# Rescheduling the modulation sums and moving a 16 MB buffer clear in a fused two-block kernel

## The chip, the cores and the metric

The kernel runs on one core of one Trainium2 chip. The core has five engines with a queue of instructions each: TensorE (PE in the profile) for matrix products, VectorE (DVE), ScalarE (ACT), GpSimd (POOL), and SyncE (SP), which here only issues transfers. They meet through semaphores. The metric is the device time of one launch in microseconds; the median of three runs is shown. Nothing else runs on the chip.

## The reference, cut to what matters

Two transformer blocks follow each other on 512 tokens of width 2048. The first has sparse attention and a state-space mixer, the second is modulated by a vector `c`, mixes again, and ends in a mixture of experts. The change touches only the modulation vectors and a buffer of the experts:

```python
mod_shared = jax.nn.silu(c) @ w_mod + b_mod            # (1, 6 * 2048); w_mod is 2048 x 12288
mod = (mod_shared + mod_layer[l])[:, None, :]
shift1, scale1, gate1, shift2, scale2, gate2 = jnp.split(mod, N_MOD, axis=-1)
h = rms_norm(x, norm1_g[l]) * (1.0 + scale1) + shift1  # start of the second block
...
ys = lax.map(expert_block, (xs, block_e)).reshape(capacity, d)
picked = ys[slot].reshape(n, TOP_K, d)                 # the two experts' rows of a token
```

## The kernel before

**Projections.** All dense products are cut into 27 chunks, numbered c = 0 to 26 in the order of the work. A chunk is 512 output columns over 16 slices (kt = 0 to 15) of the contraction, 64 matmuls in the program. The profile counts each of these fp32 matmuls twice, so a chunk is 128 there. Chunks 0 to 3 (`xbc`) feed the convolutions; 4 is narrow (`small`); 5 and 6 (`z`) run with the state-space scan woven in between; 7 and 8 are `qi`, 9 and 10 `q`, 11 `kv`, 12 and 13 `za`, and then the attention runs. Chunks 14 to 17 (`out`) end the first block, 18 to 22 start the second. The function `project` writes a chunk into the PSUM banks 0 to 3, one for each of its four tiles; the next chunk can start in a bank only when its reader has freed it. The reader is ACT in the first stage. For the `out` chunks it is DVE, which adds the residual in `work`.

**Stages.** The schedule is written by hand. `STAGES` lists the chunks between barriers: 0 to 13, then (after the attention, which stands between two barriers) 14 to 17, and so on. Each engine has its own function `stage` that goes through the chunks in order. On PE, for a chunk c, that is `project(c)`, then a modulation sum if c is in `MODSUM`, then the transposes `post(c - 1)`. On DVE it is `mod_steps`, what belongs to the scan, `mod_take` if c is in `MODSUM`, then `work(c)`; at c = 9 `work` is followed by `choose`, the search for the 128 best keys.

**Modulation.** The 2048 x 12288 matrix is read in 96 slices of 1 MB, 16 for each of the six vectors. POOL issues the loads (L578) into a ring of two slots, `mring`. DVE multiplies each slice by its value of silu(c) and adds it to `macc` (L1332 for the first slice of a vector, L1337 for the others). That is one step. Slice s may be loaded when step s - 2 is done (`mod_used`), so at most two slices stand ready. When a vector has its 16 steps, PE adds over the partitions (`mod_sum`, L762), and DVE takes the result from the bank (`mod_take`). In both queues these are plain waits: PE waits in `mod_sum` for DVE's sixteenth step, and nothing behind it on PE can run.

```python
MODSUM_AT = {(2, 4): 0, (5, 2): 1, (9, 4): 2, (13, 4): 3, (15, 4): 4}
MODSUM = {18: 5}
MODSTEPS = {0: 8, 1: 8, 2: 8, 3: 8, 8: 8, 11: 8, 12: 8, 13: 8, 14: 8, 15: 8, 16: 8}
SSD_MODSTEPS = 8
```

`MODSUM_AT` gives the place of a sum inside a chunk, as (chunk, slice kt); `MODSUM` gives those that stand behind a chunk; `MODSTEPS` says how many steps DVE makes ahead of a chunk's other work. Eight more are made inside the scan in chunks 5 and 6.

**The clear.** `ys_d` is a buffer in device memory for the experts' rows. Its part from row 1024 on, 16 MB, is set to zero by one transfer that repeats a zeroed row from SBUF. ACT issues it (L1001) near the start, behind the silu of `c`.

**Loads of the projections.** SP issues 1 MB for every four slices kt (L512), into four slots; a slot is loaded again as soon as PE has used it.

Of the kernel before, what the change touches and what calls it, by code (L numbers as in the profile page):

```python
# [11 lines left out]
P = 128  # L12
S = 512
D = 2048
TT = S // P
KD = D // P
BLK = 64
NE, NG, EPG, DE = 32, 4, 8, 256
NBLK = 48
# [78 lines left out]
def program(nc, a, out):  # L98

    ctx = ExitStack()  # L100
    with ctx:
# [229 lines left out]
                return [("T", c, j) for j in range(2)]  # L331
            return []

        MODSUM_AT = {(2, 4): 0, (5, 2): 1, (9, 4): 2, (13, 4): 3, (15, 4): 4}
        MODSUM = {18: 5}
        MODSTEPS = {0: 8, 1: 8, 2: 8, 3: 8, 8: 8, 11: 8, 12: 8, 13: 8, 14: 8, 15: 8, 16: 8}
        SSD_MODSTEPS = 8

        Z_AT = first["z"]
# [19 lines left out]
        def plan_inside(c):  # L359

            for kt in range(KD):
                if (c, kt) in MODSUM_AT:
                    plan_aux(("mod", MODSUM_AT[c, kt]))
                if (c, kt) == KI_AT:
                    plan_aux(("T", first["small"], 0))
                if (c, kt) == CUM_AT:
                    plan_aux("cum")
                if (c, kt) in FRONT_AT:
                    i = FRONT_AT[c, kt]
                    plan(("G", i), 6 + i % 2)  # L370
                    plan(("AC", i), 4)
                if (c, kt) in BACK_AT:
                    i = BACK_AT[c, kt]
                    plan(("Y", i), 5)
                    if i < 12:
                        plan(("ST", i), 6 + i % 2)
                if (c, kt) == GATED_AT:
                    for ct in range(8):
                        plan_aux(("ZT", ct))
# [162 lines left out]
        def _(pool):  # L542
            st = Steps(pool, sem("pool_done"))
            st.do(nc.gpsimd.memset(zidx[:, :], 0))
            st.do(nc.gpsimd.memset(RM[:, 0:D], 0.0), sem("rows_zero"))
            st.settle()
            pool.wait_ge(st.own, 1)
            pool.dma_start(slot_d.rearrange("(p n) o -> p (n o)", p=P), zidx[:, :]).then_inc(sem("idx_cleared"), 16)
            wm = a["w_mod_2"].rearrange("(p k) n -> p k n", k=KD)
            def heads(x):  # L550
# [2 lines left out]
            def per_head(x):  # L553
                return x.unsqueeze(2).to_broadcast([P, 16, 64])

            GROUP_AT = {34: (0, 1), 37: (2,), 41: (3,)}
            for s in range(6 * KD):
                v, kt = divmod(s, KD)
                if s == 34:
                    pool.wait_ge(small_landed, 16 * N_SMALL)  # L560
                    pool.wait_ge(sem("dtA_ready"), 1)
                    pool.wait_ge(sem("cum_exp"), 1)
                if s in GROUP_AT:
                    for c in GROUP_AT[s]:
                        if c >= 2:

                            filled(pool, ("Y", 4 * (c - 1) - 1))
                            filled(pool, ("ST", 4 * (c - 1) - 1))
                        st.do(nc.gpsimd.tensor_tensor(heads(xdt[:, c % 2, :]), heads(xs[:, c, :]), per_head(dt_[:, c, :]), ALU.mult))
                        st.settle()  # L570
                        st.do(nc.gpsimd.tensor_tensor(heads(xdd[:, c % 2, :]), heads(xdt[:, c % 2, :]), per_head(dec[:, c, :]), ALU.mult),
                              sem("xd_ready"))
                        st.do(nc.gpsimd.tensor_tensor(heads(xs[:, c, :]), heads(xs[:, c, :]), per_head(dsk[:, :]), ALU.mult), sem("skip_ready"))
                if s == 0:
                    pool.wait_ge(x_landed, 16 * TT)
                if s >= 2:
                    pool.wait_ge(mod_used, s - 1)
                pool.dma_start(mring[:, s % 2, :], wm[:, kt, v * D:(v + 1) * D]).then_inc(mod_landed[s % 2], 16)  # L578

            pool.wait_ge(mod_used, 6 * KD)  # L580
# [47 lines left out]
        def _(pe):  # L628
# [47 lines left out]

            def beside(c, kt):

                if (c, kt) in MODSUM_AT:
                    mod_sum(MODSUM_AT[c, kt])  # L680
                if (c, kt) == KI_AT:
                    pe.wait_ge(sem("ki_ready"), 1)
                    transposes(("T", first["small"], 0), [TK[:, tt, :] for tt in range(TT)])
                if (c, kt) == CUM_AT:
                    step_sums()
                if (c, kt) in FRONT_AT:
                    ssd_front(FRONT_AT[c, kt])
                if (c, kt) in BACK_AT:
                    ssd_back(BACK_AT[c, kt])
                if (c, kt) == GATED_AT:  # L690
                    for ct in range(8):
                        pe.wait_ge(sem("gated_ready"), 4)
                        transposes(("ZT", ct), [Z[:, tt, ct * P:(ct + 1) * P] for tt in range(TT)])
# [288 lines left out]
        def _(act):  # L982
# [13 lines left out]
                fn(X[:, kt, :], bk[:, :], ACT.Copy, *freed(("xT", kt)))  # L996
            act.wait_ge(small_landed, 16 * N_SMALL)
            fn(csil[:, :], ccol[:, :], ACT.Silu, sem("csil_ready"))
            act.wait_ge(sem("rows_zero"), 1)
            spare = ys_d[16 * BLK:, :].rearrange("(n p) d -> p n d", p=P)  # L1000
            act.dma_start(spare, RM[:, 0:D].unsqueeze(1).to_broadcast([P, (NBLK - 16) * BLK // P, D])).then_inc(sem("ys_cleared"), 16)  # L1001

            def take_post(c):

# [20 lines left out]
            def work(c):  # L1025
                kind = chunks[c][0]
                i = c - first[kind]
                for j in range(4):
                    key = ("P", c, j)
                    if kind == "xbc":  # L1030
                        if j == 0 and c > 0:
                            take_post(c - 1)
                        act.wait_ge(sem("conv_done"), 4 * i + j + 1)
                        dst = SL[:, j, :] if i < 2 else (bfm if i == 2 else cfm)[:, j, :]
                        fn(dst, CV[:, j % 2, :], ACT.Silu, sem("silu_done"))
                    elif kind == "z":
                        if i == 0 and j == 0:

                            act.wait_ge(sem("idx_cleared"), 16)
                            act.wait_ge(sem("ys_cleared"), 16)  # L1040
                        fn(Z[:, j, i * 512:(i + 1) * 512], filled(act, key)[:, :], ACT.Silu, *freed(key))
                    elif kind == "small":
                        fn(SM[:, j, :], filled(act, key)[:, 0:96], ACT.Copy, *freed(key))
                    elif kind in ("q", "kv", "qi"):
                        bk = filled(act, key)
                        if kind == "kv":
                            fn(V[:, j, :], bk[:, 256:512], ACT.Copy)
                        fn(T[:, j, :], bk[:, :], ACT.Copy, *freed(key))
                    elif kind == "za":
                        fn(M[:, 4 * i + j, :], filled(act, key)[:, :], ACT.Silu, *freed(key))  # L1050
                    elif kind in ("va", "ua"):
                        fn((VA if kind == "va" else UA)[:, j, :], filled(act, key)[:, :], ACT.Gelu, *freed(key))
                    elif kind in ("q2", "k2"):
                        bk = filled(act, key)
                        fn(T2[:, j, :], bk[:, :], ACT.Copy)
                        fn(SQ[:, j, :], bk[:, :], ACT.Square, *freed(key))
                    elif kind == "out2":
                        act.wait_ge(sem("part_ready"), 4 * i + j + 1)
                        fn(junk[:, 0:512], H[:, j, i * 512:(i + 1) * 512], ACT.Square, accum_out=ss[:, 4 * j + i:4 * j + i + 1])
                        st.settle()  # L1060
                        act.sem_inc(sem("part_squared"), 1)
                    elif kind == "v2":
                        fn(V2[:, j, :], filled(act, key)[:, :], ACT.Copy, *freed(key))
                if kind in ("small", "q", "kv", "qi", "va", "q2", "k2"):
                    st.settle()
                    act.sem_inc(sem("copied"), 1)
                if kind in ("va", "q2", "k2"):
                    act.wait_ge(sem("mean_ready"), ("va", "q2", "k2").index(kind) + 1)
                    fn(rs[:, 0:16], rs[:, 0:16], ACT.Sqrt, sem("root_ready"))
# [140 lines left out]
            def take_hidden(tt):  # L1210
                for q in (2, 3):
                    key = ("hT", tt, q)
                    bk = filled(act, key)
                    for k in range(4):
                        kt = 4 * q + k
                        fn(X[:, kt, tt * P:(tt + 1) * P], bk[:, k * P:(k + 1) * P], ACT.Identity, *(freed(key) if k == 3 else (None, None)),
                           scale=G1[:, kt:kt + 1], bias=MV[:, 0, kt:kt + 1])

            for tt in range(TT - 1):
                standard_row(tt)  # L1220
                square_row(tt)
# [97 lines left out]
        def _(dve):  # L1319
# [155 lines left out]
            def out_last(c):  # L1475
# [8 lines left out]

                stt(G1[:, :], MV[:, 1, :], 1.0, n1g[:, :], ALU.add, ALU.mult)
                dve.wait_ge(sem("ln_landed"), 32)
                for tt in range(TT - 1):
                    residual(tt)
                    shift_row(tt)
# [170 lines left out]

            def stage(n):
                for c in STAGES[n]:
                    for (cc, kt), vec in MODSUM_AT.items():
                        if cc == c:
                            mod_take(vec)
                    mod_steps(MODSTEPS.get(c, 0))
                    if c == Z_AT:
                        take_sums()
# [314 lines left out]
```

## Time and profile before

| | |
|---|---|
| median of 3 runs | 2437.79 us (2434.91 to 2441.44) |
| the profiled execution | 2441.44 us, its span 2439.3 us |
| PE busy | 2087.1 us, 86% of the span |
| DVE busy | 786.7 us, 32% |
| ACT busy | 356.2 us, 15% |
| POOL busy | 173.4 us, 7% |
| DMA | 500.50 MB, mean 205 GB/s |

The span runs from the first to the last instruction. Busy time of PE counts a matmul from its start to its modelled end. A time in square brackets in a timeline is the time that the engine stood idle before that row, with what ended it; "issue" names nothing that the profile shows. An engine that waits costs nothing unless the end of the program hangs on it. The first 1700 us are the projections, where PE has hardly a gap; from about 1800 us on the experts' weights set the pace.

### The profile page before, as it was taken

How to read it: one execution, taken by the hardware profiler on the slowest of the kernel's cores; microseconds unless marked ns; L12 is line 12 of the kernel's file. 1: busy time of each engine (PE TensorE's matmuls, PEld its weight loads, DVE VectorE, ACT ScalarE, POOL GpSimd, SP SyncE). 2: the span in 40 equal slices, each digit the busy share in tenths (PEclk: the TensorE clock that was granted, in tenths of full speed). 3: DMA queues.
4: the chain of work that ended last, by engine and by line, in shares of the span. 5: the costliest groups of instructions: out<-in, count | busy, mean ns of one | idle time of the engine just before them, and what ended most of it. 6: DMA issues, size and time to landing. Idle time of an engine off the chain costs nothing.

```text
span 2439.3 us, 20190 instructions
## 1 busy us (share of the span) xinstructions
PE 2087.1 (86%) x7669; PEld 1082.7 (44%) x7669; DVE 786.7 (32%) x1207; ACT 356.2 (15%) x674; POOL 173.4 (7%) x242
## 2 busy tenths in 40 slices
PE   7979999999999987999999997699637878777872
PEld 3434545444544444444444444444624445454541
DVE  0276434240583144343510001412312122212223
ACT  0011131220400013000510011211201111111110
POOL 0000031000000000001000000000021111111101
PEclk9989999999999987999999999899669898988986
DMA  6876533152135450765222221020179999999996
GB/s 223 363 309 242 167 121 138 52 195 80 35 105 218 173 193 0 297 220 186 69 69 69 86 68 53 0 78 17 69 289 420 421 420 421 420 421 420 421 421 234
DMA packets 120117, 500.50 MB, mean 205 GB/s; under 512 B 17446, under 2 KB 17724, under 8 KB 76156
## 3 DMA queue, kind: packets, MB, share of 16 engines
q1 hardware_dynamic: 86556, 316.37, 33.8%
q0 software_dynamic: 22864, 128.29, 13.9%
q10 hardware_dynamic: 10640, 55.07, 5.5%
q8 instruction: 38, 0.62, 0.1%
q14 instruction: 19, 0.16, 0.0%
HBM read 456.65 MB, written 43.04 MB: 205 GB/s over the span
## 4 chain that ended last, share of the span: by engine, by line
PE 69%; DMA 21%; DVE 5%; ACT 3%; issue 1%; POOL 0%; SPq 0%; ACTq 0%; POOLq 0%; DVEq 0%
PE bank L711 37%; DMA RM<-in_w_up 17%; PE bank L714 11%; PE bank L959 6%; PE bank L740 5%; DMA RG<-in_w_mod 2%; PE bank L649 2%; PE bank L850 1%; PE bank L917 1%; PE bank L786 1%; PE bank L877 1%; DVE RG L1337 1%; DMA RX<-ys_d,sli 1%; PE bank L836 1%; ACT RA L986 1%
## 5 line engine op out<-in xcount | busy, mean ns | idle before, releaser
L711 PE MATMUL bank<-RW,RX 128*128 128x512 f32 (+1 forms) x1792 | 741.6, 574 | 14.8 <-ACT RM L986 6.1
L711 PEld LDWEIGHTS bank<-RW,RX 128*128 128x128 f32 x1792 | 330.9, 191 | 410.8 <-issue 404.7
L959 PE MATMUL bank<-RX,RG 128*64 128x256 f32 x1088 | 290.0, 433 | 99.4 <-DMA RM<-in_w_up 96.5
L714 PE MATMUL bank<-RX,RW 128*128 128x512 f32 x768 | 339.7, 602 | 4.4 <-ACT RM L986 2.7
L959 PE MATMUL bank<-RM,RG 128*64 128x256 f32 x1088 | 290.6, 434 | 0.0
L1337 DVE SCALAR_TENSOR_TENSOR RG<-RG,ccol 128x2048 f32<-128x2048 f32 x90 | 212.0, 2356 | 163.4 <-DMA RG<-in_w_mod 158.1
L959 PEld LDWEIGHTS bank<-RX,RG 128*64 128x64 f32 x1088 | 168.3, 158 | 203.5 <-issue 150.5
L714 PEld LDWEIGHTS bank<-RX,RW 128*128 128x128 f32 x768 | 147.1, 194 | 185.4 <-issue 184.3
L959 PEld LDWEIGHTS bank<-RM,RG 128*64 128x64 f32 x1088 | 168.2, 158 | 0.0
L711 PE MATMUL bank<-RW,RM 128*128 128x512 f32 x384 | 165.8, 593 | 1.5 <-DVEq L444 0.9
L1940 DVE TENSOR_TENSOR RA<-RA,bank 128x128 f32<-128x128 f32 x34 | 9.8, 288 | 397.5 <-ACT RA L1303 397.5
L986 ACT ACTIVATE RA<-bank 128x512 f32<-128x512 f32 (+1 forms) x148 | 76.9, 570 | 393.4 <-PE bank L659 112.7
L976 PE MATMUL bank<-RW,RA 128*64 128x512 f32 x544 | 124.2, 598 | 10.1 <-DVE RA L1940 10.1
L578 POOL DMA_DIRECT2D RG<-in_w_mod x96 | 51.0, 532 | 956.3 <-DVE RG L1337 602.6
L711 PEld LDWEIGHTS bank<-RW,RM 128*128 128x128 f32 x384 | 72.6, 190 | 94.7 <-issue 94.7
L1301 ACT ACTIVATE RA<-bank 128x256 f32<-128x256 f32 x34 | 13.0, 383 | 422.7 <-PE bank L959 422.7
L944 PE MATMUL bank<-cst,RG 128*128 128x128 f32 x280 | 37.9, 279 | 41.1 <-DMA RG<-xn_d,IDX 41.1
L976 PEld LDWEIGHTS bank<-RW,RA 128*64 128x64 f32 x544 | 36.0, 136 | 73.6 <-issue 58.3
L606 POOL DMA_DIRECT2D IDX<-slot_d x70 | 37.3, 533 | 320.5 <-PE bank L944 311.5
L1926 DVE TENSOR_TENSOR RA<-bank,G 128x512 f32<-128x512 f32 x70 | 45.0, 685 | 41.0 <-PE bank L944 41.0
L740 PE MATMUL bank<-RW,RX 128*128 128x512 f32 x128 | 57.3, 609 | 0.0
L1947 DVE TENSOR_TENSOR RA<-bank,RA 128x512 f32<-128x512 f32 x68 | 43.8, 686 | 41.6 <-PE bank L976 41.6
(222 smaller groups left out, 1523.9 us busy)
## 6 DMA issues: line engine op xcount, KB each, us to landing
RG<-in_w_mod POOLq DMA_DIRECT2D x96, 1024.0 KB, 5.5
RW<-in_w_in SPq DMA_DIRECT2D x72, 1024.0 KB, 5.0
RX<-in_w_gate SPq DMA_DIRECT2D x34, 2048.0 KB, 20.7
RM<-in_w_up SPq DMA_DIRECT2D x34, 2048.0 KB, 25.3
RW<-in_w_down SPq DMA_DIRECT2D x34, 2048.0 KB, 26.4
RW<-in_w_out SPq DMA_DIRECT2D x24, 1024.0 KB, 5.2
ys_d<-RA ACTq DMA_DIRECT2D x68, 256.0 KB, 6.7
ys_d<-RM ACTq DMA_DIRECT2D x1, 16384.0 KB, 73.1
```

The lines of the kernel that those rows point to most:

```text
L578: pool.dma_start(mring[:, s % 2, :], wm[:, kt, v * D:(v + 1) * D]).then_inc(mod_landed[s % 2], 16)
L649: ins = nc.tensor.transpose(bk[0:src.shape[1], n * P:n * P + src.shape[0]], src, ident[0:src.shape[0], 0:src.shape[0]])
L711: ins = nc.tensor.matmul(banks[j][:, 0:width], act[:, kt, j * P:(j + 1) * P], W[:, s, kt % 4, 0:width], start=kt == 0, stop=kt == kk - 1)
L714: ins = nc.tensor.matmul(banks[j][:, :], W[:, s, kt % 4, j * P:(j + 1) * P], act[:, kt, :], start=kt == 0, stop=kt == kk - 1)
L740: ins = nc.tensor.matmul(bk[:, :], act[:, kt, j * P:(j + 1) * P], W[:, s, kt % 4, :], start=kt == 0, stop=kt == KD - 1)
L944: ins = nc.tensor.transpose(ps[j // 4][:, (j % 4) * P:(j % 4 + 1) * P], xgx[w][:, j, :], ident)
L959: ins = nc.tensor.matmul(ps[2][lo:lo + 64, 0:256], xgT[u][:, j, h, :], w[:, h, j, :], start=h + j == 0, stop=h + j == 8)
L976: ins = nc.tensor.matmul(ps[4 + n][64 * half:64 * half + 64, :], hb[u][:, m, :], WDt[u][:, m, 1024 * half + n * 512:1024 * half + (n + 1) ...
L986: st.do(nc.scalar.activation(dst, src, func, **kw), s, v)
L1337: st.do(v.scalar_tensor_tensor(out=dst, in0=x, scalar=sc, in1=y, op0=op0, op1=op1), s, n)
L1926: ins = v.tensor_tensor(xmul[:, part], ps[n][:, :].rearrange("p (j h s) -> p j h s", j=4, h=2), per(by_chunk(G2[:, :])[:, part], [P, 4, 2, ...
L1947: ins = v.tensor_tensor(yb[u][:, part], ps[4 + n][:, :], gate2[:, part], ALU.mult)
```

## The change

It does three things.

- The five sums that stood inside a chunk are put behind one, and the last one is moved too: vectors 0 to 5 are now summed behind chunks 2, 6, 10, 12, 14 and 16. Before, they stood in 2, 5, 9, 13, 15 and behind 18.
- The steps are dealt out anew: none ahead of chunk 0, two less in 3, two in 4, two in 9 and six in 10. The eight in the scan are kept, but are steps 24 to 31 now and were 32 to 39. From chunk 11 on nothing changes. POOL's work for the scan, which is tied to slice numbers, moves by eight with it.
- The clear is issued by POOL ahead of load 75, from a row of `RX` that POOL sets to zero there, and no longer by ACT at the start. ACT and DVE wait for it only ahead of their row work in chunk 17.

```diff
-        MODSUM_AT = {(2, 4): 0, (5, 2): 1, (9, 4): 2, (13, 4): 3, (15, 4): 4}
-        MODSUM = {18: 5}
-        MODSTEPS = {0: 8, 1: 8, 2: 8, 3: 8, 8: 8, 11: 8, 12: 8, 13: 8, 14: 8, 15: 8, 16: 8}
+        MODSUM = {2: 0, 6: 1, 10: 2, 12: 3, 14: 4, 16: 5}
+        MODSTEPS = {1: 8, 2: 8, 3: 6, 4: 2, 8: 8, 9: 2, 10: 6, 11: 8, 12: 8, 13: 8, 14: 8, 15: 8, 16: 8}
         SSD_MODSTEPS = 8
...
-            st.do(nc.gpsimd.memset(RM[:, 0:D], 0.0), sem("rows_zero"))
...
-            GROUP_AT = {34: (0, 1), 37: (2,), 41: (3,)}
+            GROUP_AT = {26: (0, 1), 29: (2,), 33: (3,)}
             for s in range(6 * KD):
                 v, kt = divmod(s, KD)
-                if s == 34:
+                if s == 26:
...
                 if s >= 2:
                     pool.wait_ge(mod_used, s - 1)
+                if s == 75:
+                    for me in ("pe", "act", "dve"):
+                        pool.wait_ge(phase[me], 1)
+                    st.do(nc.gpsimd.memset(RX[:, 0:D], 0.0))
+                    st.settle()
+                    spare = ys_d[16 * BLK:, :].rearrange("(n p) d -> p n d", p=P)
+                    pool.dma_start(spare, RX[:, 0:D].unsqueeze(1).to_broadcast([P, (NBLK - 16) * BLK // P, D])).then_inc(sem("ys_cleared"), 16)
                 pool.dma_start(mring[:, s % 2, :], wm[:, kt, v * D:(v + 1) * D]).then_inc(mod_landed[s % 2], 16)
...
-            act.wait_ge(sem("rows_zero"), 1)
-            spare = ys_d[16 * BLK:, :].rearrange("(n p) d -> p n d", p=P)
-            act.dma_start(spare, RM[:, 0:D].unsqueeze(1).to_broadcast([P, (NBLK - 16) * BLK // P, D])).then_inc(sem("ys_cleared"), 16)
...
+            act.wait_ge(sem("ys_cleared"), 16)
             for tt in range(TT - 1):
                 standard_row(tt)
```

The instructions of PE from the end of the index scores (L786, in chunk 9) on, before. The rows of L711 are the chunks 10 and 11, then L714 is chunk 12 and the first slices of 13.

```order
L786 MATMUL bank<-kiT,RH 128x512
L711 MATMUL bank<-RW,RX 128x512 x64
L649 MATMUL bank<-cst,RA 128x128 x16
L711 MATMUL bank<-RW,RX 128x512 x64
L649 MATMUL bank<-cst,RA 128x128 x16
L714 MATMUL bank<-RX,RW 128x512 x64
```

The same stretch of the changed kernel, where the lines have moved by two to four (L764 is the sum, L653 the transposes, L713 and L716 the projections).

```order
L788 MATMUL bank<-kiT,RH 128x512
L713 MATMUL bank<-RW,RX 128x512 x64
L764 MATMUL bank<-RG,cst 32x512 x4
L653 MATMUL bank<-cst,RA 128x128 x16
L713 MATMUL bank<-RW,RX 128x512 x64
L653 MATMUL bank<-cst,RA 128x128 x16
L716 MATMUL bank<-RX,RW 128x512 x64
```

A sum of four matmuls now stands behind chunk 10, ahead of the transposes of chunk 9.

DVE at the end of the search, in the changed kernel: the last three rows of `choose` (L1441), then the steps (L1336), then `mod_take` (four rows) and the rotation of chunk 10.

```order
L1441 TENSOR_SCALAR RA<-RA 128x256
L1441 TENSOR_SCALAR RA<-RA 128x384
L1441 TENSOR_SCALAR RA<-RA 128x512
L1336 SCALAR_TENSOR_TENSOR RG<-RG,ccol 128x2048 x6
L1327 TENSOR_TENSOR RG<-bank,cst 128x512
L1377 TENSOR_REDUCE MV<-RG 128x16
L1327 TENSOR_TENSOR MV<-MV,bmod 128x16
L1327 TENSOR_TENSOR MV<-MV,lmod 128x16
L1327 TENSOR_TENSOR RA<-RA,cst 128x128 x2
```

Before, the rotation followed the search directly; the six steps and the four rows of `mod_take` are new there.

POOL's queue around the clear, in the changed kernel: the loads of the modulation matrix are L582.

```order
L582 DMA RG<-in_w_mod 128x2048 x42
L578 MEMSET RX 128x2048
L581 DMA ys_d<-RX 128x16x2048
L582 DMA RG<-in_w_mod 128x2048 x21
L585 DMA RG<-in_gm_norm_g 128x512
```

The clear stands ahead of the last 21 loads; before, 55 loads stood here in one row, and the clear was in ACT's queue.

## Rows read from the trace of the kernel before

**Rows 1.** The page, part 2: PE's busy tenths in 40 slices of 61 us.

```profile
PE   7979999999999987999999997699637878777872
```

**Rows 2.** PE's timeline, chunks 1 to 3: start, duration, engine, line, what, [idle before].

```profile
81.54 55.17 PE L714 MATMUL bank<-RX,RW 128*128 128x512 f32 x128
...
172.95 1.94 PE L762 MATMUL bank<-RG,cst 128*32 128x512 f32 x8 [9.84 <-DVEq L1362]
174.81 39.90 PE L714 MATMUL bank<-RX,RW 128*128 128x512 f32 x88
...
215.02 1.94 PE L649 MATMUL bank<-cst,RA 128*128 128x128 f32 x16 [0.30 <-PE bank L714]
216.79 55.10 PE L714 MATMUL bank<-RX,RW 128*128 128x512 f32 x128
```

**Rows 3.** DVE's timeline, steps (L1337, RG); the first convolution from L1334 to 142.0.

```profile
83.61 2.35 DVE L1337 SCALAR_TENSOR_TENSOR RG<-RG,ccol 128x2048 f32<-128x2048 f32 x1
...
127.51 2.35 DVE L1337 SCALAR_TENSOR_TENSOR RG<-RG,ccol 128x2048 f32<-128x2048 f32 x1 [3.49 <-DMA RG<-in_w_mod]
129.78 0.54 DVE L1334 TENSOR_SCALAR RA<-RA,pack 128x512 f32<-128x512 f32 x1
...
142.21 4.81 DVE L1337 SCALAR_TENSOR_TENSOR RG<-RG,ccol 128x2048 f32<-128x2048 f32 x2 [0.23 <-DVE RA L1337]
```

**Rows 4.** DMA from 60 to 160 us: GB/s in 40 slices, and the issues.

```profile
GB/s 0 0 0 162 254 436 429 429 429 425 410 429 426 433 424 423 420 428 424 424 429 419 432 438 420 415 424 428 434 426 416 401 406 294 140 413 295 82 397 360
...
ys_d<-RM ACTq DMA_DIRECT2D x1, 16384.0 KB, 73.1
```

**Rows 5.** PE's timeline: start of chunk 7 behind its gap; then chunk 10.

```profile
442.80 9.81 PE L711 MATMUL bank<-RW,RX 128*128 128x512 f32 x16 [3.03 <-ACT RM L986]
...
657.14 55.20 PE L711 MATMUL bank<-RW,RX 128*128 128x512 f32 x128
```

**Rows 6.** DVE's timeline: the search's last row, then the steps of chunk 11.

```profile
711.51 0.89 DVE L1442 TENSOR_SCALAR RA<-RA 128x256 f32<-128x256 f32 x3
...
721.30 1.29 DVE L1332 TENSOR_SCALAR RG<-RG,ccol 128x2048 f32<-128x2048 f32 x1 [0.22 <-DVE RA L1328]
...
737.54 4.82 DVE L1337 SCALAR_TENSOR_TENSOR RG<-RG,ccol 128x2048 f32<-128x2048 f32 x2 [4.69 <-DMA RG<-in_w_mod]
```

**Rows 7.** PE's timeline, chunks 14 and 15.

```profile
979.08 55.17 PE L711 MATMUL bank<-RW,RM 128*128 128x512 f32 x128 [0.88 <-DVEq L444]
1034.55 17.41 PE L711 MATMUL bank<-RW,RM 128*128 128x512 f32 x40 [0.30 <-PE bank L711]
1051.89 1.07 PE L762 MATMUL bank<-RG,cst 128*32 128x512 f32 x8
1052.88 38.03 PE L711 MATMUL bank<-RW,RM 128*128 128x512 f32 x88
```

**Rows 8.** POOL's timeline: a memset of the size, and load 75.

```profile
0.92 1.80 POOL L545 MEMSET RM<- 128x2048 f32 x1
...
984.34 0.53 POOL L578 DMA_DIRECT2D RG<-in_w_mod  x1 [1.93 <-DVE RG L1337]
```

**Rows 9.** DMA issues, 975 to 1012 us: count, KB each, median us to landing.

```profile
RA<-in_ln_g ACTq DMA_DIRECT2D x1, 1024.0 KB, 20.9
RA<-in_ln_b ACTq DMA_DIRECT2D x1, 1024.0 KB, 26.2
```

**Rows 10.** DMA issues of the whole span: the loads of the ring.

```profile
RG<-in_w_mod POOLq DMA_DIRECT2D x96, 1024.0 KB, 5.5
```

**Rows 11.** DVE's timeline: last step of chunk 14, residual, start and end of `mod_take`.

```profile
1017.94 2.35 DVE L1337 SCALAR_TENSOR_TENSOR RG<-RG,ccol 128x2048 f32<-128x2048 f32 x1 [0.71 <-DMA RG<-in_w_mod]
1031.79 0.69 DVE L1337 SCALAR_TENSOR_TENSOR RH<-RH,bank 128x512 f32<-128x512 f32 x1 [11.49 <-PE bank L711]
...
1053.02 0.69 DVE L1328 TENSOR_TENSOR RG<-bank,cst 128x512 f32<-128x512 f32 x1 [15.87 <-PE bank L762]
...
1055.28 1.29 DVE L1332 TENSOR_SCALAR RG<-RG,ccol 128x2048 f32<-128x2048 f32 x1
```

More of the change, by code:

```diff
@@ L361, in plan_inside @@
             for kt in range(KD):
-                if (c, kt) in MODSUM_AT:
-                    plan_aux(("mod", MODSUM_AT[c, kt]))
                 if (c, kt) == KI_AT:
@@ L544, in _ @@
             st.do(nc.gpsimd.memset(zidx[:, :], 0))
-            st.do(nc.gpsimd.memset(RM[:, 0:D], 0.0), sem("rows_zero"))
             st.settle()
-            pool.wait_ge(st.own, 1)
             pool.dma_start(slot_d.rearrange("(p n) o -> p (n o)", p=P), zidx[:, :]).then_inc(sem("idx_cleared"), 16)
@@ L677, in beside @@
             def beside(c, kt):
-                if (c, kt) in MODSUM_AT:
-                    mod_sum(MODSUM_AT[c, kt])
                 if (c, kt) == KI_AT:
@@ L1039, in work @@
                             act.wait_ge(sem("idx_cleared"), 16)
-                            act.wait_ge(sem("ys_cleared"), 16)
                         fn(Z[:, j, i * 512:(i + 1) * 512], filled(act, key)[:, :], ACT.Silu, *freed(key))
@@ L1486, in out_last @@
                 dve.wait_ge(sem("ln_landed"), 32)
+                dve.wait_ge(sem("ys_cleared"), 16)
                 for tt in range(TT - 1):
@@ L1662, in stage @@
                 for c in STAGES[n]:
-                    for (cc, kt), vec in MODSUM_AT.items():
-                        if cc == c:
-                            mod_take(vec)
                     mod_steps(MODSTEPS.get(c, 0))
```

## The prediction

> **What bounds the kernel now.** I read the page first. Over the first 28 slices PE is busy nine tenths or more nearly throughout [rows 1]; later the experts' weights set the pace, and nothing is moved there. So what counts is where PE stands still up to about 1280 us, and all that is added or saved there reaches the end, since every later phase waits for the one before it. Next I read PE's timeline. In chunk 2 the sum of vector 0 holds PE for 9.84 us, and the releaser is DVE [rows 2]. DVE's timeline tells why: it made eight steps ahead of the first convolution, which therefore began only at 129.78 us, and its steps waited for loads [rows 3]. Those loads shared the DMA engines with the clear, which took 73.1 us from issue to landing while all transfers together ran at about 425 GB/s [rows 4]. The sums in chunks 5, 9, 13 and 15 cost PE only their own duration: the one of 15 takes 1.07 us and its sixteenth step was over at 1020.29 us, long before [rows 7, 11]. So the old places had slack, except the first. For each new place I ask when DVE's sixteenth step is over, and when PE arrives.
>
> **Vector 0, behind chunk 2.** Without steps ahead of it, the first convolution starts as soon as chunk 0 is there, at about 82 us. It takes 12.4 us (129.78 to the step at 142.21 [rows 3]), so its transposes behind chunk 1 no longer wait. Chunk 1 ends at 136.71 [rows 2]; with 0.30 and 1.77 us for the transposes, as at 215.02 and 216.79, chunk 2 starts at 138.8, takes 55.10 and ends at 193.9. The sum, 0.3 later, takes 1.0. The next transposes start at 195.2, where they started at 215.02: **19.8 us gained**, of it 9.84 the wait, 4.8 the late start of chunk 2, and the rest the half clock of TensorE: the sum took 1.94 us where 1.07 is usual, and 88 matmuls took 39.90 us where 38.03 is usual [rows 2, 7]. DVE is in time: the second convolution ends near 149.5, and eight steps take about 29 us in quiet traffic (two steps stand ready, then 7.8 us for each pair: 5.5 us of landing [rows 10] and one step of 2.35), so 178.5, 15 us early. At the pace under the clear, 7.3 us a step (six in the 43.9 us from 85.96 to 129.86 [rows 3]), they would end at 208; but the clear is gone.
>
> **Vector 1, behind chunk 6.** Its steps end within the chunk. The 1.0 us of the sum falls into the 3.03 us in which PE waits for ACT to free the banks [rows 5]; it is gone from chunk 5. **1.0 gained.** If that cover fails, nothing is gained.
>
> **Vector 2, behind chunk 10.** This is the first new wait. Six of its sixteen steps stand ahead of chunk 10's other work on DVE, and so behind the search. The search ends at 712.40 [rows 6]; chunk 10 ends on PE at 712.34 [rows 5]. So PE arrives just as DVE begins the six steps. The same place of the queue shows their price: from 721.30 to 742.36 are six steps, 21.06 us, the first of them 1.06 us cheaper than the others [rows 6], so 22.1. PE stands for 22.2 us. Behind it on PE wait the transposes of chunk 9 and chunk 11, and ACT and DVE wait for those. Then the sum at half clock, 1.94, and 1.9 more until the clock is back, by the row after the 9.84 us wait. Less 1.0 for the sum in chunk 9: 22.2 + 1.94 + 1.9 - 1.0 = **25.0 lost**. Bounds: with loads that cost nothing six steps take 6 x 2.4 = 14.5; at 7.3 us a step, four of the six pay that: 34.
>
> **Vector 3, behind chunk 12.** Steps as before, nothing late: 1.07 in chunk 12 for 1.07 in 13. **0.**
>
> **Vector 4, behind chunk 14, and the clear.** This is the second new wait. At 979.2 us 72 steps are done in both kernels. Step 73 frees the slot for load 75, which was issued at 984.34 [rows 8]. Now POOL first makes a memset (1.80 us, [rows 8]), settles and issues the clear at about 986.5. Load 75 stands behind it in POOL's only queue. Loads of one queue land in order here: ln_g and ln_b, issued half a microsecond apart behind four tiles of x, land after 20.9 and 26.2 us [rows 9]. So load 75 lands after the clear's 16.78 MB. At 425 GB/s they take 39.5 us alone, but 4 MB of x, ln_g and ln_b and 4.2 MB for chunk 15 move beside them: 25.0 MB / 425 GB/s = 58.8 us, to 1045.3. Then 2.5 us for load 75 and 18.8 us for the five steps 75 to 79 (two stand ready, three wait for a load issued only then, 5.5 us each [rows 10]): the sum may start at 1066.6. PE ended chunk 14 at 1034.25 [rows 7] and stands 32.4 us. Behind the sum DVE must take it before it adds chunk 14's residual and frees the banks: 2.0 to the start of `mod_take`, 2.26 for it, 0.69 for the first tile and 0.1 [rows 11]. Chunk 15 starts at 1071.6 and not at 1034.55: 37.1, and 1.9 for the clock, less the 1.0 of the old sum in 15: **38.0 lost**. The clear's duration has two bounds: 39.5 us (nothing beside it) and 73.1 (its own row, more beside it). I take 58.8, between them, since about 8 MB move beside it where about 14 did. POOL's issue of so many rows may cost more than the 0.53 us of one load, up to 16 times that, 8.5.
>
> The Trainium skill (DMA: Bandwidth & Descriptors, section Bandwidth) lists 79.0 us for a transfer of 16 MB from POOL's queue. By that the loss in this place would be 58 us and the total 67; the trace has 73.1 us for these bytes in company, so I stay below it.
>
> **Vector 5, behind chunk 16.** The sixteenth step is early, but the banks again come free only behind `mod_take`: 1.13 + 2.26 + 0.77 us instead of 0.3, so 3.9, and about 2 for the clock (behind the 3.03 us gap 16 matmuls took 9.81 us [rows 5], where chunk 10's rate gives 6.9). Less 1.0 for the sum behind 18: **4.9 lost**. Between 3 and 7.
>
> Nothing waits for the clear later: chunk 17 starts more than 100 us after it has landed. POOL's work for the scan keeps its place relative to DVE's steps.
>
> **Sum.** -19.8 - 1.0 + 25.0 + 0 + 38.0 + 4.9 = +47.1 us. On the profiled execution's 2441.44 that is 2488.5; this execution lay 3.65 us above the median, so I predict 2437.8 + 47.1 = 2484.9, said as **2485 us**.
>
> **Rivals.**
>
> *The loads don't wait for the clear* (total +14). If its rows and those of load 75 interleave, the steps go at 7.3 us each, six from 984.0 end at 1027.9, before PE is there, and this place costs what chunk 16's does: -19.8 - 1.0 + 25.0 + 4.9 + 4.9 = +14.0, 2452 us. For it: the clear and the loads did share the engines at 80 to 140 us [rows 3, 4]; against it: they were in two queues then, and in one queue the landings are in order [rows 9]. The Trainium skill speaks for it (same page, Issuing engines are not separate DMA queues): transfers of all issuers interleave on the same engines.
>
> *The loads cease to bind* (not slower). The mechanism is the ring: if two ready slots and quiet traffic let the loads keep up with DVE in both places, the wait behind the search is six bare steps, 14.5 us, and the one in chunk 14 is nil. That is 14.0 - 7.7 = +6.3, 2444 us, within what counts as no change; it becomes a gain when the wait behind the search falls under 8 us. Against it: in the same place the steps waited 4.69 us for a load with nothing beside them [rows 6].
>
> *The first gain doesn't come* (total +60, 2498 us). If steps 8 to 15 keep the pace of 7.3 us, vector 0 is ready at 208 and PE waits 13 us as it did. Against it: that pace belongs to the clear.
>
> *The clear is slow* (+61, 2499 us): 73.1 us instead of 58.8, and with 8 us for its issue 2507. This is the upper end of my own case.
>
> **How the numbers follow.** Both new waits hold: 0.78, from 2437.8 + 27.8 = 2466 (clear at 39.5 us) to 2507. Interleaving: 0.09. Loads cease to bind: 0.04. First gain fails: 0.05. Something unseen: 0.04. About 0.3%, 7.3 us, is what a measurement of this kernel can tell from no change. Faster by more than that: 0.02, from the last case. Within: 0.05. Slower: 0.93. The range is 2462 to 2508; it leaves out the interleaving and the not slower case.
>
> **What would show it.** In the changed profile: no wait of PE at vector 0's sum, and transposes at about 195 us; a wait of about 22 us for DVE at the sum behind chunk 10; a wait of about 32 us behind chunk 14, and above it on DVE a wait of some 58 us for the load of step 75; POOL's clear at about 986 us plus what the places before have shifted (4 us later), with 50 to 70 us to landing; a 3 to 4 us gap behind chunk 16. I am wrong if DVE's step 75 starts soon after step 74, if PE finds vector 2 ready, or if the clear lands much later than 73 us.

## The result and the profile after

The changed kernel takes **2478.3 us** (median of four runs, 2475.13 to 2484.21), beside 2436.35 us (2433.13 to 2441.44) of the kernel before. The ratio is 1.0173, 95% interval 1.0146 to 1.0200. On 2436.35 that is +42 us, between +36 and +49. The forecast was +47, 2485 us. The change makes the kernel slower, by 1.7%.

The profiled execution of after took 2473.52 us, 4.8 under its median; that of before took 2441.44 us, 5.1 above the median of these four. So the two traces differ by 32.4 us in their spans and not by 42. The place of this difference is found below.

The page of after: the head, PE's row of part 1, PE's tenths in slices of 62 us (part 2), and the chain that ended last, by engine (part 4).

```profile
span 2471.7 us, 20192 instructions
...
PE 2072.5 (84%) x7669; PEld 1077.3 (44%) x7669; DVE 788.0 (32%) x1207; ACT 357.5 (14%) x674; POOL 176.1 (7%) x243
...
PE   7999999999969978579999999679728787877771
...
PE 62%; DMA 21%; DVE 7%; issue 6%; another core or an unknown queue 2%; ACT 2%; POOL 0%; SPq 0%; ACTq 0%; POOLq 0%; DVEq 0%
```

PE's instructions are the same in number. Against [rows 1] the 7 of the third slice is gone; a 6 in the twelfth (680 to 742 us) and a 5 with a 7 behind it in the seventeenth and eighteenth (989 to 1112) show where PE now pauses. The list of PE's waits names the releasers: line, what released it, total, count, longest.

```profile
PE bank L764 <- DVEq L1361: 56.8, 2, 36.1
PE bank L713 <- DVE RH L1336: 3.1, 1, 3.1
PE bank L742 <- DVE RH L1336: 3.0, 1, 3.0
```

Two waits of a sum (L764) for DVE, where one of 9.84 us stood before, and two short waits of a chunk's first matmul for banks that DVE frees late. PE's timeline puts each in its place: start, duration, engine, line, what, [idle before].

```profile
193.87 1.06 PE L764 MATMUL bank<-RG,cst 128*32 128x512 f32 x8 [0.30 <-PE bank L716]
194.86 1.97 PE L653 MATMUL bank<-cst,RA 128*128 128x128 f32 x16
...
421.52 7.11 PE L713 MATMUL bank<-RW,RX 128*128 128x512 f32 x16 [2.04 <-ACT RM L988]
...
707.95 1.94 PE L764 MATMUL bank<-RG,cst 128*32 128x512 f32 x8 [20.79 <-DVEq L1361]
709.81 3.68 PE L653 MATMUL bank<-cst,RA 128*128 128x128 f32 x16
714.75 55.17 PE L713 MATMUL bank<-RW,RX 128*128 128x512 f32 x128 [1.27 <-ACT RA L988]
...
1059.89 1.94 PE L764 MATMUL bank<-RG,cst 128*32 128x512 f32 x8 [36.05 <-DVEq L1361]
1064.95 57.06 PE L713 MATMUL bank<-RW,RM 128*128 128x512 f32 x128 [3.13 <-DVE RH L1336]
1122.31 55.17 PE L713 MATMUL bank<-RW,RM 128*128 128x512 f32 x128 [0.30 <-PE bank L713]
1177.79 1.07 PE L764 MATMUL bank<-RG,cst 128*32 128x512 f32 x8 [0.30 <-PE bank L713]
1181.84 1.22 PE L742 MATMUL bank<-RW,RM 128*128 128x512 f32 x1 [2.98 <-DVE RH L1336]
```

These answer [rows 2] (first two lines), [rows 5] (the next four) and [rows 7]. The first sum finds its vector ready; those of vectors 2 and 4 wait 20.79 and 36.05 us and then run at the half clock (1.94 for 1.06 us).

DVE's timeline tells what it did in those two waits. It answers [rows 6] and [rows 11].

```profile
686.32 0.89 DVE L1441 TENSOR_SCALAR RA<-RA 128x256 f32<-128x256 f32 x3
687.32 4.82 DVE L1336 SCALAR_TENSOR_TENSOR RG<-RG,ccol 128x2048 f32<-128x2048 f32 x2
695.18 4.82 DVE L1336 SCALAR_TENSOR_TENSOR RG<-RG,ccol 128x2048 f32<-128x2048 f32 x2 [3.05 <-DMA RG<-in_w_mod]
702.86 2.35 DVE L1336 SCALAR_TENSOR_TENSOR RG<-RG,ccol 128x2048 f32<-128x2048 f32 x1 [2.85 <-DMA RG<-in_w_mod]
705.39 2.35 DVE L1336 SCALAR_TENSOR_TENSOR RG<-RG,ccol 128x2048 f32<-128x2048 f32 x1 [0.18 <-DMA RG<-in_w_mod]
...
1041.96 2.35 DVE L1336 SCALAR_TENSOR_TENSOR RG<-RG,ccol 128x2048 f32<-128x2048 f32 x1 [57.08 <-DMA RG<-in_w_mod]
...
1061.88 0.69 DVE L1327 TENSOR_TENSOR RG<-bank,cst 128x512 f32<-128x512 f32 x1 [2.20 <-PE bank L764]
...
1064.12 0.69 DVE L1336 SCALAR_TENSOR_TENSOR RH<-RH,bank 128x512 f32<-128x512 f32 x1
```

Behind the search come six steps in 20.4 us (687.32 to 707.74). Before the step at 1041.96 DVE waits 57.08 us for a load. Which one, POOL's queue shows (it answers [rows 8]), and under it the DMA issues from 975 to 1100 us, which answer [rows 4, 10]: queue, count, KB each, median us to landing.

```profile
973.68 1.80 POOL L578 MEMSET RX<- 128x2048 f32 x1 [1.69 <-DVE RG L1336]
975.78 1.17 POOL L581 DMA_DIRECT2D ys_d<-RX  x1 [0.30 <-POOL RX L578]
976.95 0.55 POOL L582 DMA_DIRECT2D RG<-in_w_mod  x1
...
ys_d<-RX POOLq DMA_DIRECT2D x1, 16384.0 KB, 62.9
RG<-in_w_mod POOLq DMA_DIRECT2D x15, 1024.0 KB, 5.2
```

The clear is issued at 975.78 and lands 62.9 us later, at 1038.7. (It was forecast near 990. Chunk 14 starts at 968.66 and not at 979.08, since the stretches before it were shorter than forecast; measured from that start the issue is 0.3 us early.) Load 75, issued 1.2 us behind it in the same queue, is there at 1041.96. With nothing of that size ahead, such a load takes 5.2 us.

The whole difference between the traces, by the starts of the same instructions on PE (us):

| stretch | before | after | difference | forecast |
|---|---|---|---|---|
| start to the transposes ahead of chunk 3 | 215.02 | 194.86 | -20.2 | -19.8 |
| to the start of chunk 10 | 442.12 | 437.09 | -5.0 | -2.0 |
| chunk 10 to the start of 11 | 58.87 | 82.80 | +23.9 | +26.0 |
| chunk 11 to attention | 176.97 | 175.34 | -1.6 | 0 |
| attention | 86.10 | 78.57 | -7.5 | 0 |
| chunk 14 to the start of 16 | 112.14 | 153.65 | +41.5 | +38.0 |
| chunk 16 to the start of 19 | 181.73 | 186.27 | +4.5 | +4.9 |
| the rest | 1166.3 | 1163.1 | -3.2 | 0 |
| sum | 2439.3 | 2471.7 | +32.4 | +47.1 |

(The forecast's -1.0 for the sum that leaves chunk 9 stands in the second row and not in the third.) Where it named a term, trace and forecast differ by at most 3.5 us. The 15 us between the sums lie mainly where it had nothing, half of them in attention, -7.5 us with the same work. Attention in a view of windows, before first: length, busy time of PE, PEld, DVE, ACT and POOL, then granted clock, DMA share and GB/s.

```profile
892.98:979.08 86.10, 62.74 (x185) 35.47 (x185) 34.32 (x96) 31.54 (x85) 0.00 (x0) 0.78 0.04 13
```

```profile
890.09:968.66 78.57, 55.00 (x184) 31.03 (x185) 34.25 (x96) 31.54 (x85) 0.00 (x0) 0.87 0.04 14
```

DVE and ACT are as busy as before; PE does the same matmuls in 55.00 us instead of 62.74, at a granted clock of 0.87 instead of 0.78.

### The profile page after: what moved, and what is told of

It is laid out like the page before. It is cut to its first block, busy times and chain, and to the rows that moved or that the text cites. A ratio compares the mean times of both kernels' runs of the same rounds, so it can differ in the third digit from the quotient of the medians.

```text
span 2471.7 us, 20192 instructions
## 1 busy us (share of the span) xinstructions
PE 2072.5 (84%) x7669; PEld 1077.3 (44%) x7669; DVE 788.0 (32%) x1207; ACT 357.5 (14%) x674; POOL 176.1 (7%) x243
## 4 chain that ended last, share of the span: by engine, by line
PE 62%; DMA 21%; DVE 7%; issue 6%; another core or an unknown queue 2%; ACT 2%; POOL 0%; SPq 0%; ACTq 0%; POOLq 0%; DVEq 0%
PE bank L713 32%; DMA RM<-in_w_up 16%; PE bank L716 11%; PE bank L961 6%; PE bank L742 5%; DMA RG<-in_w_mod 2%; PE bank L653 2%; DVE RG L1336 1%; DVE RA L1438 1%; PE bank L919 1%; PE bank L788 1%; DVE m L1435 1%; PE bank L879 1%; DMA RX<-ys_d,sli 1%
## 5 line engine op out<-in xcount | busy, mean ns | idle before, releaser
L713 PE MATMUL bank<-RW,RX 128*128 128x512 f32 (+1 forms) x1792 | 736.9, 571 | 13.2 <-ACT RM L988 5.1
L713 PEld LDWEIGHTS bank<-RW,RX 128*128 128x128 f32 x1792 | 329.4, 190 | 405.9 <-issue 400.0
L716 PE MATMUL bank<-RX,RW 128*128 128x512 f32 x768 | 333.4, 593 | 4.4 <-ACT RM L988 2.7
L1336 DVE SCALAR_TENSOR_TENSOR RG<-RG,ccol 128x2048 f32<-128x2048 f32 x90 | 213.3, 2370 | 184.0 <-DMA RG<-in_w_mod 178.1
L716 PEld LDWEIGHTS bank<-RX,RW 128*128 128x128 f32 x768 | 144.9, 191 | 180.2 <-issue 178.9
L713 PE MATMUL bank<-RW,RM 128*128 128x512 f32 x384 | 167.4, 598 | 4.3 <-DVE RH L1336 3.1
L582 POOL DMA_DIRECT2D RG<-in_w_mod x96 | 51.2, 533 | 1013.5 <-DVE RG L1336 736.0
L713 PEld LDWEIGHTS bank<-RW,RM 128*128 128x128 f32 x384 | 73.4, 192 | 99.2 <-issue 97.7
L742 PE MATMUL bank<-RW,RM 128*128 128x512 f32 x128 | 56.8, 605 | 3.0 <-DVE RH L1336 3.0
## 6 DMA issues: line engine op xcount, KB each, us to landing
RX<-in_w_gate SPq DMA_DIRECT2D x34, 2048.0 KB, 20.7
ys_d<-RX POOLq DMA_DIRECT2D x1, 16384.0 KB, 62.9
```

The source lines that it names most:

```text
L713: ins = nc.tensor.matmul(banks[j][:, 0:width], act[:, kt, j * P:(j + 1) * P], W[:, s, kt % 4, 0:width], start=kt == 0, stop=kt == kk - 1)
L716: ins = nc.tensor.matmul(banks[j][:, :], W[:, s, kt % 4, j * P:(j + 1) * P], act[:, kt, :], start=kt == 0, stop=kt == kk - 1)
L742: ins = nc.tensor.matmul(bk[:, :], act[:, kt, j * P:(j + 1) * P], W[:, s, kt % 4, :], start=kt == 0, stop=kt == KD - 1)
L1336: st.do(v.scalar_tensor_tensor(out=dst, in0=x, scalar=sc, in1=y, op0=op0, op1=op1), s, n)
```

## Experiments

All times are medians; the first four kernels share one set of runs of the kernel before (2434.97 us, 11 runs), the last three another (2432.7 us, 11 runs).

**1. The new order of the vectors alone, the clear left in ACT's queue at the start.** It tells the loss of the order from that of the clear, and whether the first gain needs the clear gone. Before, with three tables changed (and `GROUP_AT` shifted with them):

```diff
-        MODSUM_AT = {(2, 4): 0, (5, 2): 1, (9, 4): 2, (13, 4): 3, (15, 4): 4}
-        MODSUM = {18: 5}
-        MODSTEPS = {0: 8, 1: 8, 2: 8, 3: 8, 8: 8, 11: 8, ...}
+        MODSUM_AT = {}
+        MODSUM = {2: 0, 6: 1, 10: 2, 12: 3, 14: 4, 16: 5}
+        MODSTEPS = {1: 8, 2: 8, 3: 6, 4: 2, 8: 8, 9: 2, 10: 6, 11: 8, ...}
```

> The changed kernel's places and steps, with the clear issued by ACT at the start as before. Theory (the early gain comes from dealing out the steps, the late loss from the clear standing ahead of loads in POOL's queue): vector 0's sum finds its steps done in spite of the clear beside them (15 us of slack, about 10 used), the 36 us wait behind chunk 14 is gone and only the 4 to 5 us of the sum, its taking and the clock stay. About 2478 - 37 = 2441 us. Rival (the early gain comes from the clear's absence): PE waits 8 us or more at vector 0's sum, some 13 to 20 us more in all, 2454 to 2461 us.

Measured: 2443.29 us, ratio 1.0036 [1.0021, 1.0050]. PE's timeline in it (L762 is the sum, L711 a projection), then the clear, and DVE's first and last of the steps 8 to 15:

```profile
194.21 1.06 PE L762 MATMUL bank<-RG,cst 128*32 128x512 f32 x8 [0.30 <-PE bank L714]
...
708.38 1.94 PE L762 MATMUL bank<-RG,cst 128*32 128x512 f32 x8 [20.69 <-DVEq L1362]
...
1034.50 1.06 PE L762 MATMUL bank<-RG,cst 128*32 128x512 f32 x8 [0.30 <-PE bank L711]
1038.70 2.05 PE L711 MATMUL bank<-RW,RM 128*128 128x512 f32 x2 [3.14 <-DVE RH L1337]
...
ys_d<-RM ACTq DMA_DIRECT2D x1, 16384.0 KB, 63.7
...
152.78 4.81 DVE L1337 SCALAR_TENSOR_TENSOR RG<-RG,ccol 128x2048 f32<-128x2048 f32 x2 [0.21 <-DVE RA L1337]
...
178.60 2.35 DVE L1337 SCALAR_TENSOR_TENSOR RG<-RG,ccol 128x2048 f32<-128x2048 f32 x1 [0.18 <-DMA RG<-in_w_mod]
```

Vector 0 is ready in time here too: its steps end at 181 us and PE comes at 194. The clear, issued at 67.4, has landed at 131.1, so it can slow only the first eight steps; the last eight start at 152.78 and take 28 us. The wait behind the search is the same 20.7 us, and that of vector 4 is gone. What its new place costs by itself is the 3.14 us for the banks. So the order costs 8 us in sum and the clear's new place the other 34 or so. The rival by which the first gain fails, because the steps 8 to 15 keep the pace that loads have beside the clear, fell: in no run with the new order was the clear still moving when they were made.

**2. The clear as late as in the change, but in ACT's queue.** If the order within POOL's queue makes the 57 us, this removes them with the same bytes at nearly the same time; if shared DMA engines make them, they stay. POOL keeps the memset at step 75, and ACT issues behind its loads of `ln_g` and `ln_b`:

```diff
 # pool, s == 75
-    st.do(nc.gpsimd.memset(RX[:, 0:D], 0.0))
-    st.settle()
-    pool.dma_start(spare, RX[:, 0:D]...).then_inc(sem("ys_cleared"), 16)
+    st.do(nc.gpsimd.memset(RX[:, 0:D], 0.0), sem("rows_zero"))
 # act, behind ln_b
+    act.wait_ge(sem("rows_zero"), 1)
+    act.dma_start(spare, RX[:, 0:D]...).then_inc(sem("ys_cleared"), 16)
```

> The changed kernel with the clear at the same moment but in ACT's queue behind ln_b; POOL only makes the zero row ahead of load 75. Theory (order within one queue): the loads go on beside the clear at about 7 us a step, six steps take 44 us, PE waits 0 to 5 us behind chunk 14, total about 2442 us. Rival (the bytes of the clear are what is waited for, whatever the queue): the wait of DVE's step 75 and the 36 us of PE stay, 2475 to 2480 us.

Measured: 2442.82 us, ratio 1.0031 [1.0012, 1.0051]. The first step behind ACT's issue, the sum of vector 4, the clear itself, and last the same step before:

```profile
993.63 2.35 DVE L1336 SCALAR_TENSOR_TENSOR RG<-RG,ccol 128x2048 f32<-128x2048 f32 x1 [7.46 <-DMA RG<-in_w_mod]
...
1036.69 1.07 PE L761 MATMUL bank<-RG,cst 128*32 128x512 f32 x8 [0.30 <-PE bank L710]
...
ys_d<-RX ACTq DMA_DIRECT2D x1, 16384.0 KB, 95.6
...
991.54 2.35 DVE L1337 SCALAR_TENSOR_TENSOR RG<-RG,ccol 128x2048 f32<-128x2048 f32 x1 [7.50 <-DMA RG<-in_w_mod]
```

The clear took longer (95.6 us), and the loads now pass beside it: DVE's step waited 7.46 us, as it did before without any clear there. No step waited over 8.1 us while the clear ran, and PE waited for none of them in chunks 14 to 16. The loss of 34 us is a matter of the queue, not of the time at which the bytes move.

**3. The six steps put ahead of the search.** It tells whether the wait behind chunk 10 comes from the place on DVE alone.

```diff
-        MODSTEPS = {..., 8: 8, 9: 2, 10: 6, 11: 8, ...}
+        MODSTEPS = {..., 8: 8, 9: 8, 11: 8, ...}
```

> The changed kernel with the six steps of chunk 10 made ahead of chunk 9 (8 there, 0 in chunk 10), the sum still behind chunk 10. Theory: DVE stands idle between the rotation of chunk 8 and the index scores, so the steps cost nothing there, and the 20.8 us wait with its half clock goes: 23 to 25 us less, 2454 us. Rival (the search ends with chunk 10 and holds PE by the rotation anyway): less than 5 us gained, 2474 to 2478 us.

Measured: 2459.85 us, ratio 1.0112 [1.0086, 1.0138], some 18 us under after by the medians, where 23 to 25 were expected. The sum behind chunk 10 on PE, and DVE's first row of the index scores behind the steps:

```profile
688.33 1.06 PE L764 MATMUL bank<-RG,cst 128*32 128x512 f32 x8 [0.30 <-PE bank L713]
...
609.95 1.36 DVE L1331 TENSOR_SCALAR RA<-RA,wi 128x256 f32<-128x256 f32 x3 [23.33 <-ACT RA L988]
```

All eight steps fit into time in which DVE had waited for ACT; 23.33 us of it were still left, and nothing was late behind them. In the trace chunk 10 and what follows it up to chunk 11 took 59.9 us where after took 82.8, so the expected 23 us came in their place. Of them 21.7 were left at the start of chunk 19 and 18.6 at the end; why the last stretch gave some back wasn't found. The wait behind chunk 14 stayed (36.50 us).

**4. The old order with only the clear moved.** It tells whether the change's wait needs the new place of vector 4's sum. With the sum inside chunk 15 PE might pass it by, as the sum comes 17 us later.

```diff
-            st.do(nc.gpsimd.memset(RM[:, 0:D], 0.0), sem("rows_zero"))
-            act.dma_start(spare, RM[:, 0:D]...).then_inc(sem("ys_cleared"), 16)
+                if s == 75:
+                    ... memset(RX) ... pool.dma_start(spare, RX[:, 0:D]...)
```

> The kernel before with only the clear moved to POOL ahead of load 75. Theory (DVE must finish the eight steps of chunk 14 before it frees the banks, wherever the sum stands): PE waits some 36 us at the start of chunk 15, 39 with the clock; at the start the steps no longer run beside the clear, so vector 0 is ready in time even in the old place, 14 to 18 us gained; total +21 to +25, 2457 to 2461 us. Rival (it is the place of the sum that makes the late wait): PE goes on into chunk 15 and waits only at its slice 4, 17 us less: about 2441 us.

Measured: 2450.87 us, ratio 1.0072 [1.0051, 1.0094], 6 us under the lower end of what I expected. PE's timeline (L716 a projection, L767 the sum):

```profile
1044.87 19.69 PE L716 MATMUL bank<-RW,RM 128*128 128x512 f32 x40 [36.73 <-DVE RH L1339]
1064.50 1.07 PE L767 MATMUL bank<-RG,cst 128*32 128x512 f32 x8
```

The wait is as long as in after, 36.73 us, though the sum comes behind it. PE waits for the banks: DVE's steps stand ahead of chunk 14's residual, whichever way PE's own queue is written. Early in the kernel the 9.84 us wait was gone as well (the transposes came at 195.7, 19 us earlier). So either cure alone, the new order or the clear's removal, brings nearly the whole early gain, and the two don't add. Of the missing 6 us, 5.6 are in attention, which took 80.5 us here at a granted clock of 0.85.

**5. Half of the clear left out** (rows 1024 to 2047 of the buffer aren't written, the rows from 2048 on are). If load 75 waits for the bytes ahead of it, the wait shrinks with them.

```diff
-                    spare = ys_d[16 * BLK:, :]...
+                    spare = ys_d[32 * BLK:, :]...
```

> The changed kernel with half of the clear left out (rows 1024 to 2047 of the experts' buffer are not set to zero; 8 MB and not 16). Theory (the bytes that stand ahead of load 75 are what DVE waits for): 8.39 MB less at 425 GB/s is 20 us less, so PE's wait behind chunk 14 falls from 36 to about 16 us and the time to about 2458 us. Rival (a fixed cost of so large a transfer on POOL's queue): the wait falls by less than 8 us, above 2470 us.

Measured: 2454.14 us, ratio 1.0085 [1.0069, 1.0100], where some 2458 were expected.

```profile
1037.95 1.93 PE L764 MATMUL bank<-RG,cst 128*32 128x512 f32 x8 [12.27 <-DVEq L1361]
...
ys_d<-RX POOLq DMA_DIRECT2D x1, 8192.0 KB, 38.3
```

PE waits 12.27 instead of 36.05 us: 23.8 for 8.39 MB, where these bytes take 19.7 at 425 GB/s and the landing fell by 24.6. In both runs the wait is the clear's time to landing less about the same constant (26.9 and 26.0 us): it goes with the bytes, and the rival of a fixed cost falls.

**6. The clear behind vector 4's last load** (`if s == 80`). The wait of vector 4 should go, and a shorter one for the banks of chunk 15 should come.

> The changed kernel with the clear ahead of load 80 and not 75, so behind all loads of vector 4. Theory (what is late is what stands behind the clear): the wait at vector 4's sum goes to 0; now step 80 waits for the clear, about 35 us, DVE's eight steps of chunk 15 end near the end of that chunk, and PE waits 2 to 8 us for chunk 15's banks instead; 2444 to 2450 us. Rival (the clear costs PE its length wherever it stands in POOL's queue): a wait of 25 to 40 us at the start of chunk 16, about 2478 us.

Measured: 2457.02 us, ratio 1.0102 [1.0085, 1.0119]; 7 us above the upper end of what I expected. DVE's first step of vector 5, its last one ahead of chunk 15's residual, and the start of chunk 16 on PE:

```profile
1064.59 1.29 DVE L1331 TENSOR_SCALAR RG<-RG,ccol 128x2048 f32<-128x2048 f32 x1 [30.07 <-DMA RG<-in_w_mod]
...
1096.18 2.35 DVE L1336 SCALAR_TENSOR_TENSOR RG<-RG,ccol 128x2048 f32<-128x2048 f32 x1 [3.89 <-DMA RG<-in_w_mod]
1098.45 0.68 DVE L1336 SCALAR_TENSOR_TENSOR RH<-RH,bank 128x512 f32<-128x512 f32 x1
...
1099.28 57.77 PE L713 MATMUL bank<-RW,RM 128*128 128x512 f32 x128 [12.71 <-DVE RH L1336]
```

The sum of vector 4 waited no more, the step behind the clear waited 30.07 us, and PE 12.71 where I had 2 to 8. The place of the wait was right: behind vector 5's first eight steps on DVE stands chunk 15's residual, which frees the banks. Its size was not. I had the steps end with the chunk; they ended at 1098.5, 12 us behind it (1086.6). They took 34 us from the end of the wait, where the same eight took 30.6 us before; what slowed them isn't shown. It is the mechanism of experiment 4 one chunk later.

**7. A version of what the runs showed.** The new order only where it gains (vectors 0, 1 and 3), vector 2 behind chunk 9 with all its steps ahead of the search, vectors 4 and 5 at their old places, the clear at the start in ACT's queue (`GROUP_AT` shifted as in experiment 1).

```diff
-        MODSUM_AT = {(2, 4): 0, (5, 2): 1, (9, 4): 2, (13, 4): 3, (15, 4): 4}
-        MODSUM = {18: 5}
-        MODSTEPS = {0: 8, 1: 8, 2: 8, 3: 8, 8: 8, 11: 8, ...}
+        MODSUM_AT = {(15, 4): 4}
+        MODSUM = {2: 0, 6: 1, 9: 2, 12: 3, 18: 5}
+        MODSTEPS = {1: 8, 2: 8, 3: 6, 4: 2, 8: 8, 9: 8, 11: 8, ...}
```

> Clear at the start as before; vectors 0 and 1 as in the changed kernel; vector 2 with eight steps ahead of chunk 9 and summed behind it; vector 3 behind 12; vectors 4 and 5 at their old places. By the measured steps: 20 us of the first wait gained, 1.0 in chunk 6 and 3 to 4 of clock in chunks 7 and 13, no wait behind the search, no wait for banks behind 14 and 16: 23 to 25 us below before, about 2411 us. Rival (one of the costs is not where the theory puts it, and moves on to a later phase): 2420 us or more.

Measured: 2414.16 us (2405.94 to 2418.9, six runs), ratio 0.9917 [0.9895, 0.9938]: 18.5 us faster than before (15 to 26 by the interval), and some 60 faster than the change when each is set against its own runs of before. The sums of vectors 0, 2 and 4 on PE, and chunk 17's first matmul:

```profile
194.64 1.06 PE L762 MATMUL bank<-RG,cst 128*32 128x512 f32 x8 [0.30 <-PE bank L714]
...
604.56 1.06 PE L762 MATMUL bank<-RG,cst 128*32 128x512 f32 x8 [0.30 <-PE bank L711]
...
1019.04 1.06 PE L762 MATMUL bank<-RG,cst 128*32 128x512 f32 x8
...
1113.85 1.52 PE L740 MATMUL bank<-RW,RM 128*128 128x512 f32 x3 [0.30 <-PE bank L711]
```

No sum waits for DVE, and chunk 17 starts 32.9 us earlier than before and 68.0 earlier than in after. Of the 32.9 us, 9.6 come from attention (76.5 us, granted clock 0.89); the 23 left are what the expected terms give. By the medians the expected 23 to 25 us were missed by some 5. The six times fall into 2406 to 2410 and 2418 to 2419 us, and the trace is of one of the first group (2409.99), so it can't tell where the slower three lose some 9 us more.

## Where the prediction held and where it missed

**Vector 0 (-19.8).** Held: the trace has -20.2, the sum at 193.87 without a wait, the transposes at 194.86 where 195.2 was forecast. One reason in it was too strong. "But the clear is gone" was put as the condition for steps in time; experiment 1 had the clear at its old place and the same gain, because the clear had landed (131.1) before the steps 8 to 15 began (152.78). The new order alone suffices (steps ended at 181, PE came at 194), and experiment 4 shows that the clear's removal alone suffices too.

**Vector 1 (-1.0).** Held, but something came on top. The sum hides in ACT's gap (2.04 us left of 3.03), and the 16 matmuls behind it took 7.11 us instead of the 9.81 of [rows 5]. The sum kept PE at work where it had stood still, and in this execution the clock was not taken back. In the other six profiles with the sum at this place these 16 took 7.1 us three times and 8.8 three times, and 8.8 also in experiment 4 with the sum at its old place, so the 2.7 is no sure gain.

**Vector 2 (+25.0, or +26.0 from chunk 10 to 11).** Held as a mechanism, 2.1 us too high. The wait was 20.79 and not 22.2 us: the six steps took 20.4, since a load held them up for 3.05, 2.85 and 0.18 us, against the 4.69 of [rows 6] on which I had priced them. The 1.9 for the clock was paid in another place: not in chunk 11, which took the usual 55.17 us, but in the transposes ahead of it, 3.68 us for 1.94. Experiment 3 confirms the cause.

**Vector 3 (0).** Held: the sum at 829.35 took 1.07 us with 0.30 ahead.

**Vector 4 and the clear (+38.0).** The mechanism held in each link: POOL's queue, the load at its back, DVE's wait (57.08 us, some 58 forecast), five steps in 17.7 us (18.8), the banks. The term mis-sized is the clear's duration, 62.9 for 58.8 us. Load 75 came 3.3 us behind it and not 2.5, and the steps gave 1.1 back; PE's wait was 36.05 instead of 32.4, and the whole +41.5. POOL's issue took 1.17 us, far from its bound of 8.5. I had counted 25.0 MB in motion up to its landing; in its 62.9 us 26.3 MB moved, at 418 GB/s. Experiments 2, 4 and 5 show that the loss hangs on the queue and on the bytes ahead.

The Trainium skill (DMA: Bandwidth & Descriptors, section Bandwidth) lists 79.0 us for 16 MB loaded into SBUF from POOL's queue; the clear is a write of that size. From POOL's queue it took 62.9 us here and 51.1 in experiment 6, from ACT's 95.6 in experiment 2, each time with other transfers beside it. So the traces don't agree with the 79.0 us, nor with any one figure.

**Vector 5 (+4.9).** Held: +4.5 between the starts of chunks 16 and 19, of it 2.98 us of wait and 1.5 of clock.

**The rivals.** Interleaving within POOL's queue fell by the 57.08 us wait. The Trainium skill's rule of which it was made (same page, Issuing engines are not separate DMA queues) holds between two issuers: experiment 2 has loads of POOL and ACT's clear side by side. Within one issuer's queue, here, the later load waited. Loads that cease to bind fell too: between steps DVE still waited up to 3.05 us for them. The slow clear (73.1 us) lay on the right side of my value but was not reached.

**Sum.** 47.1 forecast, 42 measured in medians (36 to 49), 32.4 in the two spans. The rows of the table that have a term sum up to 44.7 in the trace. That this is so close to 47.1 is in part luck, as two misses of 3.0 and 2.1 us on one side and one of 3.5 on the other partly cancel. The other 12.3 us lie in stretches to which the forecast gave nothing: 7.5 in attention at a higher granted clock; 1.6 in the chunks 11 to 13, of it 1.5 behind a gap in chunk 13 (40 matmuls took 18.88 us before, where 17.41 is usual); and 3.2 in the rest, whose cause wasn't found.

The kernel's code does nothing in attention that the change moved. Profiles of kernels with the same attention gave 86.1, 85.5 and 85.2 us at 0.78 (before, experiments 1 and 2), 80.5 at 0.85 (4), 78.1 to 78.6 at 0.87 (after, 3, 5 and 6) and 76.5 at 0.89 (7). The executions of one kernel differ too, the longer ones at a lower mean clock: after's five have spans of 2471.7, 2473.3, 2475.4, 2477.5 and 2482.3 us at 0.923, 0.923, 0.921, 0.919 and 0.917. Only the first was traced, so where in the others the time goes isn't known. What decides which level attention gets wasn't found: the kernels at 0.85 and more all had the clear at the late place in POOL's queue, or (experiment 7) another order, while those at 0.78 had it in ACT's. One profile of each can't tell such a rule from chance. The terms of the single stretches are therefore safer than the sum.

## What to carry to other kernels

Put a large transfer that nobody waits for into a queue in which no small, urgent load stands behind it; the bytes cost TensorE no wait there (experiment 2), and 36 us where they share a queue with a ring of loads. For every wait that is moved, ask both whether the producer has a long job ahead of it (the search) and what is queued behind it on the producer (the residual that frees the banks); either one decides. Experiment 6 asked both and had the place of the new wait right, but gave it 2 to 8 us where it took 12.71: the price of the steps in between has to be read from a row, too. Two cures of one wait don't add: look at whether the cheaper one is enough.

## What the runs showed of the hardware that I had not expected

- The same attention phase, with gaps of some us between groups of matmuls, ran at granted clocks from 0.78 to 0.89 in profiles of nine kernels: 86.1 to 76.5 us, a spread of 9.6 us, more than three of the six terms of the forecast.
- POOL's issue of the 16,384 KB transfer took 1.17 us and that of 8,192 KB 0.90 (experiment 5), where a load of 1,024 KB takes 0.53 to 0.55: not in proportion to the rows.
- One transfer of 16.78 MB took 51.1, 62.9, 73.1 and 95.6 us in four kernels (experiment 6, after, before, experiment 2), while all transfers together moved at 405 to 421 GB/s in the mean of these stretches. Its duration says what else moved, and not how fast the engines were.
